# Third layer: GpSimd computes the second half of the low part of the eight query weight blocks

## The chip, the cores and the metric

The kernel runs on one core of one Trainium2 chip. The metric is the device time of one execution in microseconds (us); the time of a kernel is the median of its runs. Engines are written as in the profile: PE is TensorE, DVE is VectorE, ACT is ScalarE, POOL is GpSimd, SP is the engine whose queue issues the transfers. Times of single instructions are given from the start of the span of the profiled execution.

## What is computed

The reference is a transformer of four layers on 256 tokens of width 1024, in float32. The change lies in the third layer's attention: 16 meta tokens are put in front (T = 272), one projection gives queries, keys, values and an index, and each token attends to the 64 keys that the index ranks highest.

```python
def dsa_attention(h, w_in, q_gain, k_gain, w_out, cos, sin, topk):
    q, k, v, qi, ki, wi = jnp.split(h @ w_in, list(A_SPLITS), axis=-1)
    q = rope(rms_norm_2(q.reshape(B, T, A_Q_HEADS, HEAD_DIM), q_gain), cos, sin)
    k = rope(rms_norm_2(k.reshape(B, T, A_KV_HEADS, HEAD_DIM), k_gain), cos, sin)
    qi = rope(qi.reshape(B, T, IDX_HEADS, IDX_DIM), cos, sin)
    ...
    score = jnp.einsum('qh,qhs->qs', w_blk, jax.nn.relu(logits))
    score = jnp.where(causal, score, -jnp.inf)
    _, idx = lax.top_k(score, topk)
    ...
    p = jax.nn.softmax(s, axis=-1).astype(v_s.dtype)
    return jnp.einsum('qgrk,qkgd->qgrd', p, v_sel)
```

## The kernel before

All weights come as one stream of 391 blocks of 128 x 1024 float32 (512 KB). A block passes a ring of four slots (RING = 4) in four steps:

- SP loads it into `raw` (`load`, L2386), as soon as the slot's former block has its low part (semaphore `w_lo`), because then `raw` is no longer read;
- ACT rounds it to its high part `whi` (`split_hi`, L318 to L323, semaphore `w_hi`), once PE has done with the block that was in the slot (`w_used`);
- DVE subtracts to get the low part `wlo = raw - whi` (`split_lo`, L325 to L329, semaphore `w_lo`), three blocks ahead of PE;
- PE multiplies (`unit_mm`, L331): eight times high by high, high by low, low by high, 24 matmuls, with 128 x 272 moving columns in this layer.

Each engine has a program of its own, in an order written out by hand, and they meet at semaphores only. In this layer the list `DSA` (L88) gives the order of 17 blocks: `ki`, `qi0` to `qi3`, `dk0`, `dk1`, `dv0`, `dv1`, `dq0` to `dq7` (index key, index queries, keys, values, queries). They have the numbers 0 to 16 here. `dsa_pe`, `dsa_act`, `dsa_dve`, `dsa_pool` and the loop in the SP program (L2407) go through the list once:

- PE: the block's matmuls, then small steps on the block before, `first(i - 1)`: for a value block three transposes (L1828 to L1830), which wait for its evacuation; for a query block six matmuls for the norm (L1821).
- ACT: high part of block i + 3, evacuation of a query block (L1987), its square and norm.
- DVE: evacuation of the other blocks (L2048), low part of block i + 3 (L328), key norms (L2056), the sine half of the rotary embedding of block i - 2 (L2067), in blocks 5 to 8 the sum of the index scores (L2095), from block 9 on the search for the 64 largest scores (L2210, L2212, 20 steps for the two token tiles).
- SP: for block i its "swap", four transfers that exchange halves of heads, from the evacuated block (or the normed key) into `yr` (L1790), which L2067 waits for; and the load of block i + 7. The swap of a key block comes after the load that stands in the next place of the loop.
- POOL: the cosine half (L2188) of each block, after its evacuation or key norm, and the sum of the halves of the block two before (L2165), which waits for L2067.

After the list come the attention's scores (L919), the masked maxima on DVE (L966), the exponentials on ACT (L975), the transposes of the weights (L844) and the products with the values (L937).

The SP loop, which matters most here:

```python
for i in range(len(DSA)):
    if i == 15:
        dsa_swap_sp(sp, 15)
        dsa_swap_sp(sp, 16)
    elif i < 15 and rope_of(i) is not None and DSA[i][0] != "dk":
        dsa_swap_sp(sp, i)
    load(n0 + lead + i)
    if i >= 1 and DSA[i - 1][0] == "dk":
        dsa_swap_sp(sp, i - 1)
```

Of the kernel before, what the change touches and what calls it, by code (L numbers as in the profile page):

```python
# [21 lines left out]
ALU = mybir.AluOpType  # L22
ACT = mybir.ActivationFunctionType
AX = mybir.AxisListType
F32 = mybir.dt.float32
# [22 lines left out]
RING = 4  # L48
AHEAD = RING - 1
UNIT = DC * P  # L50
# [10 lines left out]
START = {}  # L61
# [96 lines left out]
def program(nc, stream, xT, metaT, gains, consts, relh, decay, out):  # L158
    with ExitStack() as ctx:
# [3 lines left out]
        def sem(name):  # L163
            return ctx.enter_context(nc.semaphore(name))

        def sems(names):
            return [sem(name) for name in names.split()]
# [83 lines left out]
        def const(name):  # L251
            a, b = CCOL[name]
            return c_t[:, a:b]
# [11 lines left out]
        def hidden_at(t, at, cols):  # L265
# [11 lines left out]
        consts_cast, bias_set, stored = sems("consts_cast bias_set stored")  # L277
        w_loaded = sems("w_loaded0 w_loaded1 w_loaded2 w_loaded3")
        w_hi, w_lo, w_used, evac = sems("w_hi w_lo w_used evacuated")
        u_hi, u_lo, squares, acc_done, stat_ready, rstd_ready = sems(  # L280
            "u_hi u_lo squares acc_done stat_ready rstd_ready")
        u2_hi, u2_lo = sems("u2_hi u2_lo")
# [42 lines left out]
        def split_lo(dve, n, w=UNIT):  # L325
            s = n.mod(RING)
            dve.wait_ge(w_hi, (n + 1).value())
            dve.tensor_tensor(wlo[:, s, 0:w], raw[:, s, 0:w], whi[:, s, 0:w].bitcast(F32),  # L328
                              ALU.subtract).then_inc(w_lo, 1)  # L329
# [34 lines left out]
        def u_chunk(norm):  # L364

            return lambda i: (u_lo, 8 * norm + i + 1)
# [1385 lines left out]
        def dsa_bank(i):  # L1752
            return bank[(BSTART["ki"] + i) % 4 if i < 15 else i - 9]
# [38 lines left out]
        def dsa_pe(pe):  # L1792
            n0, b0 = START["ki"], BSTART["ki"]

            def unit(i):
                pe.wait_ge(evac, b0 + i - 3)
                if i >= 4:
                    name, j = DSA[i - 4]
                    if name in RFIRST:
                        pe.wait_ge(y_rstd, RFIRST[name] + j + 1)  # L1800
                    elif name == "dv":
                        pe.wait_ge(v_stored, VFIRST["dv"] + j + 1)
                    elif name == "ki":
                        pe.wait_ge(wi_done, 4)
                if i == 15:
                    pe.wait_ge(ix_relu, 24)
                unit_mm(pe, At(n0 + i), dsa_bank(i)[:, 0:T], uhi, ulo, WHOLE, x=u_chunk(BETWEEN) if i == 0 else None)
                if i == 0:
                    norm_pe(pe, BETWEEN, WHOLE)
# [223 lines left out]
        def dsa_dve(dve, link):  # L2033
# [66 lines left out]
            for i in range(len(DSA)):  # L2100
                if 5 <= i < 9:
                    if i == 5:
                        dve.wait_ge(ix_clear, 2)
                    index(i - 5)
                if DSA[i][0] not in ("qi", "dq"):
                    unit(i)
                if i < 15:
                    split_lo(dve, At(n0 + i + AHEAD))
                if i >= 1 and DSA[i - 1][0] == "dk":
                    normed(i - 1)  # L2110
                if i >= 2 and DSA[i - 2][0] != "dk":
                    second(i - 2)
                if i == 1:
                    weights(0)
                if 1 <= i < 5:
                    x2_dve(dve, 2 * (i - 1))
                    x2_dve(dve, 2 * (i - 1) + 1)
                for n in range(2 * TOPK_STEPS * (i - 9) // 8, 2 * TOPK_STEPS * (i - 8) // 8):
                    if n >= 0:
                        topk_step(dve, link, n // TOPK_STEPS, n % TOPK_STEPS)  # L2120
                if i >= 2 and DSA[i - 2][0] == "dk":
                    second(i - 2)
# [30 lines left out]
        def dsa_rope(i):  # L2153
            name, j = DSA[i]
            first = {"ki": 4 * T, "qi": 0, "dk": K0, "dq": Q0}[name]
            return scr[:, first + j * T:first + j * T + T]

        def dsa_pool(pool):
            units = [i for i in range(len(DSA)) if rope_of(i) is not None]

            def add(o):
                pool.wait_ge(y_sin, o + 1)
                pool.wait_ge(y_cos, o + 1)
                dst = dsa_rope(units[o])
                pool.tensor_tensor(dst, dst, mc[:, o % 2, :], ALU.add).then_inc(y_turned, 1)  # L2165

            def gather(t):
                pool.wait_ge(y_turned, ROPED["dq"] + 4 * t + 4)
                pool.tensor_copy(tailq[:, 64 * t:64 * t + 64].rearrange("p (c n) -> p c n", n=META),
                                 q_all[:, 4 * t:4 * t + 4, 256:T]).then_inc(t_gather, 1)  # L2170

            for o, i in enumerate(units):
                if o >= 2:
                    add(o - 2)
                    pool.wait_ge(y_turned, o - 1)
                if o == ROPED["dq"] + 6:
                    gather(0)
                if DSA[i][0] == "dk":
                    pool.wait_ge(y_norm, rms_of(i) + 1)
                    y = y2[:, rms_of(i) % 2, :]  # L2180
                else:
                    pool.wait_ge(evac, BSTART["ki"] + i + 1)
                    y = dsa_slot(i)
                if DSA[i][0] == "ki":
                    pool.wait_ge(ki_copied, 16)
                if DSA[i][0] == "dq":
                    pool.wait_ge(q_tables, 2)
                pool.tensor_tensor(mc[:, o % 2, :], y, cosg if DSA[i][0] == "dq" else const("cos"), ALU.mult).then_inc(y_cos, 1)  # L2188
            add(len(units) - 2)
            add(len(units) - 1)  # L2190
            gather(1)
# [183 lines left out]
        @block.sync  # L2375
        def _(sp):
            sp.dma_start(g_t[:, :], gains).then_inc(gains_loaded, 16)
            for i in range(4):
                if i == 2:
                    sp.dma_start(raw[:, 0, :], stream[0]).then_inc(w_loaded[0], 16)  # L2380
                sp.dma_start(h[:, 2 * i:2 * i + 2, FIRST], xT[:, 2 * i:2 * i + 2, :]).then_inc(x_loaded[i], 16)
            for s in range(1, RING):
                sp.dma_start(raw[:, s, :], stream[s]).then_inc(w_loaded[s], 16)
            sp.dma_start(c_t[:, :], consts).then_inc(consts_loaded, 16)
            sp.dma_start(h[:, :, 0:META], metaT).then_inc(meta_loaded, 16)
            def load(n):  # L2386
                sp.wait_ge(w_lo, n - RING + 1)
                sp.dma_start(raw[:, n % RING, :], stream[n]).then_inc(w_loaded[n % RING], 16)

            def loads(first, end):  # L2390
                with sp.Fori(first // RING, end // RING) as it:
                    for s in range(RING):
                        sp.wait_ge(w_lo, it * RING + (s - RING + 1))
                        sp.dma_start(raw[:, s, :], stream[bass.ds(it * RING + s, 1)].rearrange("a p n -> (a p) n")).then_inc(
                            w_loaded[s], 16)

            lead = AHEAD + RING
            mix0 = START["mix"] + lead
            for n in range(RING, mix0):
                load(n)  # L2400
            for j, (kind, i) in enumerate(MIX):
                load(mix0 + j)
                if kind == "m":
                    mix_swap_sp(sp, i // 2, i % 2)
            again = -(-(mix0 + len(MIX)) // RING) * RING
            for n in range(mix0 + len(MIX), again):
                load(n)  # L2407
            n0 = START["ki"]
            first = n0 // RING * RING
            loads(again, first)  # L2410
            for n in range(first, n0 + lead):
                load(n)
# [9 lines that stand above are left out]
            n = n0 + lead + len(DSA)  # L2422
            again = -(-n // RING) * RING
            for n in range(n, again):
                load(n)
            loads(again, UNITS // RING * RING)
            for n in range(UNITS // RING * RING, UNITS):
                load(n)
            for m in range(DC):
                sp.wait_ge(evac, BSTART["dn3"] + m + 1)  # L2430
                sp.dma_start(out[:, m, :], h[:, m, META:T]).then_inc(stored, 16)
            sp.wait_ge(stored, 16 * DC)
# [269 lines left out]
```

## Time and profile before

| | |
|---|---|
| median of 3 runs | 1272.98 us (1271.99 to 1273.52) |
| the profiled execution | 1271.43 us |
| its span, first to last instruction | 1269.6 us |
| TensorE's mean granted clock | 0.997 of full speed |
| PE busy | 1247.4 us (98%) |
| PE's weight loads busy | 1201.8 us (95%) |
| DVE busy | 801.1 us (63%) |
| ACT busy | 732.7 us (58%) |
| POOL busy | 368.2 us (29%) |

The span is the time from the first to the last instruction; the execution is some 2 us longer. Busy shares are averages over the whole program. The 17 blocks of the third layer and the attention behind them lie between about 628 and 730 us.

### The profile page before, as it was taken

How to read it: one execution, taken by the hardware profiler on the slowest of the kernel's cores; microseconds unless marked ns; L12 is line 12 of the kernel's file. 1: busy time of each engine (PE TensorE's matmuls, PEld its weight loads, DVE VectorE, ACT ScalarE, POOL GpSimd, SP SyncE). 2: the span in 40 equal slices, each digit the busy share in tenths (PEclk: the TensorE clock that was granted, in tenths of full speed). 3: DMA queues.
4: the chain of work that ended last, by engine and by line, in shares of the span. 5: the costliest groups of instructions: out<-in, count | busy, mean ns of one | idle time of the engine just before them, and what ended most of it. 6: DMA issues, size and time to landing. Idle time of an engine off the chain costs nothing.

```text
span 1269.6 us, 28119 instructions
## 1 busy us (share of the span) xinstructions
PE 1247.4 (98%) x10218; PEld 1201.8 (95%) x10218; DVE 801.1 (63%) x1417; ACT 732.7 (58%) x1368; POOL 368.2 (29%) x413
## 2 busy tenths in 40 slices
PE   6999999999999999999999899999999999999999
PEld 6988999999998999999989599999999889999999
DVE  5687755556577655556699975555447766655444
ACT  6566666654455566666566854444446776544433
POOL 2011344421000144431133037760001220678100
PEclk9999999999999999999999899999999999999999
DMA  7542565566665465666555055555556433655654
GB/s 269 177 137 83 189 193 182 185 203 205 206 189 161 134 196 182 184 183 216 181 165 152 13 167 186 168 182 182 170 164 195 152 128 115 187 185 187 197 188 154
DMA packets 65766, 218.76 MB, mean 172 GB/s; under 512 B 9152, under 2 KB 13456, under 8 KB 65552
## 3 DMA queue, kind: packets, MB, share of 16 engines
q1 hardware_dynamic: 63344, 210.99, 52.9%
q10 hardware_dynamic: 2336, 6.58, 1.7%
q8 instruction: 59, 0.97, 0.3%
q14 instruction: 27, 0.22, 0.1%
HBM read 214.04 MB, written 1.08 MB: 169 GB/s over the span
## 4 chain that ended last, share of the span: by engine, by line
PE 78%; issue 10%; POOL 4%; DVE 4%; ACT 3%; DMA 1%; POOLq 0%; ACTq 0%; SPq 0%; DVEq 0%
PE bank L344 23%; PE bank L346 22%; PE bank L345 22%; POOL scratch L590 1%; POOL scratch L588 1%; PE bank L937 1%; DVE wlo L328 1%; PE bank L922 1%; POOL alo L592 1%; PE bank L919 1%; PE bank L1171 1%; DVE scratch L578 1%; ACT ahi L563 1%; PE bank L844 1%; ACT prob L975 1%
## 5 line engine op out<-in xcount | busy, mean ns | idle before, releaser
L328 DVE TENSOR_TENSOR wlo<-raw,whi 128x1024 fp32r<-128x1024 f32 (+1 forms) x391 | 479.8, 1228 | 163.3 <-ACT whi L323 162.5
L344 PE MATMUL bank<-uhi,whi 128*128 128x256 f32 (+1 forms) x1824 | 525.2, 288 | 11.2 <-DVE wlo L328 10.2
L346 PE MATMUL bank<-uhi,wlo 128*128 128x256 f32 (+1 forms) x1824 | 517.6, 284 | 0.0
L345 PE MATMUL bank<-ulo,whi 128*128 128x256 f32 (+1 forms) x1824 | 517.0, 283 | 0.0
L323 ACT ACTIVATE whi<-raw 128x1024 fp32r<-128x1024 f32 (+1 forms) x391 | 407.6, 1045 | 183.6 <-PE bank L346 175.4
L344 PEld LDWEIGHTS bank<-uhi,whi 128*128 128x128 f32 x1824 | 344.8, 189 | 19.4 <-issue 16.7
L346 PEld LDWEIGHTS bank<-uhi,wlo 128*128 128x128 f32 x1824 | 345.1, 189 | 0.0
L345 PEld LDWEIGHTS bank<-ulo,whi 128*128 128x128 f32 x1824 | 343.8, 188 | 0.5
L344 PE MATMUL bank<-ahi,whi 128*128 128x256 f32 (+1 forms) x1168 | 332.9, 285 | 0.4 <-DVE wlo L328 0.4
L346 PE MATMUL bank<-ahi,wlo 128*128 128x256 f32 (+1 forms) x1168 | 330.8, 283 | 0.0
L345 PE MATMUL bank<-alo,whi 128*128 128x256 f32 (+1 forms) x1168 | 330.4, 283 | 0.0
L344 PEld LDWEIGHTS bank<-ahi,whi 128*128 128x128 f32 x1168 | 220.4, 189 | 2.6 <-issue 1.4
L346 PEld LDWEIGHTS bank<-ahi,wlo 128*128 128x128 f32 x1168 | 220.6, 189 | 0.0
L345 PEld LDWEIGHTS bank<-alo,whi 128*128 128x128 f32 x1168 | 219.7, 188 | 0.3
L626 POOL TENSOR_TENSOR scratch<-scratch 128x272 f32<-128x272 f32 (+1 forms) x64 | 96.9, 1514 | 25.4 <-DVE scratch L615 25.4
L425 POOL TENSOR_TENSOR sum_of_squares<-sum_of_squares,scratch 128x256 f32<-128x256 f32 (+1 forms) x48 | 42.8, 892 | 180.8 <-ACT scratch L402 176.6
L605 ACT ACTIVATE ahi<-scratch 128x272 f32 (+1 forms) x64 | 27.2, 426 | 92.9 <-DVE scratch L615 92.9
L615 DVE SCALAR_TENSOR_TENSOR scratch<-bank,rstd 128x272 f32<-128x272 f32 (+1 forms) x64 | 27.7, 433 | 82.5 <-PE bank L346 80.4
L425 POOL TENSOR_TENSOR sum_of_squares<-scratch 128x256 f32<-128x256 f32 (+1 forms) x8 | 6.9, 862 | 242.8 <-ACT scratch L402 236.4
L578 DVE TENSOR_TENSOR scratch<-bank,scratch 128x256 f32<-128x256 f32 x44 | 18.6, 424 | 85.3 <-POOL scratch L590 85.3
L592 POOL TENSOR_TENSOR alo<-scratch,ahi 128x256 f32 x44 | 43.4, 985 | 53.1 <-ACT ahi L563 53.1
L588 POOL TENSOR_TENSOR scratch<-scratch 128x256 f32<-128x256 f32 x44 | 32.4, 736 | 86.9 <-ACT scratch L560 86.9
(287 smaller groups left out, 1220.6 us busy)
## 6 DMA issues: line engine op xcount, KB each, us to landing
raw<-stream SPq DMA_DIRECT2D x391, 512.0 KB, 3.7
scratch<-decay ACTq DMA_DIRECT2D x8, 416.0 KB, 3.8
scratch<-relh ACTq DMA_DIRECT2D x8, 384.0 KB, 3.6
scratch<-scratch SPq DMA_DIRECT2D x60, 34.0 KB, 2.4
constants<-consts SPq DMA_DIRECT2D x1, 1300.0 KB, 10.7
h<-xT SPq DMA_DIRECT2D x4, 256.0 KB, 5.2
out<-h SPq DMA_DIRECT2D x8, 128.0 KB, 3.4
scratch<-scratch SPq DMA_DIRECT2D x16, 16.0 KB, 3.0
```

The lines of the kernel that those rows point to most:

```text
L323: act.activation(whi[:, s, 0:w], raw[:, s, 0:w], ACT.Copy).then_inc(w_hi, 1)
L328: dve.tensor_tensor(wlo[:, s, 0:w], raw[:, s, 0:w], whi[:, s, 0:w].bitcast(F32), ALU.subtract).then_inc(w_lo, 1)
L344: pe.matmul(dst, hi, a, start=first and i == 0, stop=False)
L345: pe.matmul(dst, hi, b, start=False, stop=False)
L346: mm = pe.matmul(dst, lo, a, start=False, stop=last and i == chunks - 1)
L425: pool.tensor_tensor(acc[:, cols], first, sq_all[:, m, cols], ALU.add).then_inc(acc_done, 1)
L578: dve.tensor_tensor(mval[:, j, cols], bank[(b0 + 2 * j + 1).mod(4)][:, 0:width(cols)], tgate[:, j, cols], ALU.mult).then_inc(evac, 1)
L588: pool.tensor_tensor(tgate[:, j, cols], gate[:, j, cols], egate[:, j, cols], ALU.mult).then_inc(t_ready, 1)
L592: pool.tensor_tensor(hidden_at(alo_t, At(j, it, 2), cols), mval[:, j, cols], hidden_at(ahi_t, At(j, it, 2), cols).bitcast(F32), ALU.subtra ...
L605: act.activation(hidden_at(ahi_t, At(j, it, 4), cols), gate[:, j % 2, cols], ACT.Square).then_inc(a_hi, 1)
L615: dve.scalar_tensor_tensor(out=gate[:, j % 2, cols], in0=bank[(b0 + j).mod(4)][:, 0:width(cols)], scalar=0.0, in1=rstd[:, 0, cols], op0=AL ...
L626: pool.tensor_tensor(mval[:, j % 2, cols], gate[:, j % 2, cols], gate[:, j % 2, cols], ALU.mult).then_inc(a_sq, 1)
```

## The change

A new semaphore `w_lo_half` and a function `half_lo_pool`. For the eight query blocks (`half_of`: places 9 to 16 of the list) DVE's L328 computes the columns 0 to 511 of the low part, and POOL the columns 512 to 1023. POOL does `dq0` and `dq1` directly behind the cosine half of `dk1`, and `dq2` to `dq7` behind the cosine halves of `dq0` to `dq5`. PE waits for both halves before such a block's matmuls. `load` waits for both halves before it overwrites a slot in which such a block was.

```diff
         w_hi, w_lo, w_used, evac = sems("w_hi w_lo w_used evacuated")
+        w_lo_half = sem("w_lo_half")
...
                 if i == 15:
                     pe.wait_ge(ix_relu, 24)
+                if half_of(i):
+                    pe.wait_ge(w_lo_half, i - DQ0 + 1)
                 unit_mm(pe, At(n0 + i), dsa_bank(i)[:, 0:T], uhi, ulo, WHOLE, x=u_chunk(BETWEEN) if i == 0 else None)
...
                 if i < 15:
-                    split_lo(dve, At(n0 + i + AHEAD))
+                    split_lo(dve, At(n0 + i + AHEAD), UNIT // 2 if half_of(i + AHEAD) else UNIT)
...
+        DQ0 = DSA.index(("dq", 0))
+
+        def half_of(i):
+            return DQ0 <= i < DQ0 + 8
+
+        def half_lo_pool(pool, j):
+            n = START["ki"] + DQ0 + j
+            s, c = n % RING, UNIT // 2
+            pool.wait_ge(w_hi, n + 1)
+            pool.tensor_tensor(wlo[:, s, c:], raw[:, s, c:], whi[:, s, c:].bitcast(F32), ALU.subtract).then_inc(w_lo_half, 1)
...
                 pool.tensor_tensor(mc[:, o % 2, :], y, cosg if DSA[i][0] == "dq" else const("cos"), ALU.mult).then_inc(y_cos, 1)
+                if DSA[i] == ("dk", 1):
+                    half_lo_pool(pool, 0)
+                    half_lo_pool(pool, 1)
+                if DSA[i][0] == "dq" and DSA[i][1] < 6:
+                    half_lo_pool(pool, DSA[i][1] + 2)
...
             def load(n):
                 sp.wait_ge(w_lo, n - RING + 1)
+                if half_of(n - RING - START["ki"]):
+                    sp.wait_ge(w_lo_half, n - RING - START["ki"] - DQ0 + 1)
                 sp.dma_start(raw[:, n % RING, :], stream[n]).then_inc(w_loaded[n % RING], 16)
```

**POOL, around the key and the first query blocks.** Before (L2188 is the cosine half, L2165 the sum; the first two rows are `dk0`'s cosine half and the sum of `qi3`):

```order
L2188 TENSOR_TENSOR scratch<-scratch,constants 128x272 [waits y_norm,y_turned]
L2165 TENSOR_TENSOR scratch<-scratch 128x272 [waits y_cos,y_sin]
L2188 TENSOR_TENSOR scratch<-scratch,constants 128x272 [waits y_norm,y_turned]
L2165 TENSOR_TENSOR scratch<-scratch 128x272 [waits y_cos,y_sin]
L2188 TENSOR_TENSOR scratch<-scratch 128x272 [waits q_tables,evacuated,y_turned]
L2165 TENSOR_TENSOR scratch<-scratch 128x272 [waits y_cos,y_sin]
```

and with the change (L2202 is the cosine half, L2179 the sum, L2170 the new half block):

```order
L2202 TENSOR_TENSOR scratch<-scratch,constants 128x272 [waits y_norm,y_turned]
L2179 TENSOR_TENSOR scratch<-scratch 128x272 [waits y_cos,y_sin]
L2202 TENSOR_TENSOR scratch<-scratch,constants 128x272 [waits y_norm,y_turned]
L2170 TENSOR_TENSOR wlo<-raw,whi 128x512 [waits w_hi] x2
L2179 TENSOR_TENSOR scratch<-scratch 128x272 [waits y_cos,y_sin]
L2202 TENSOR_TENSOR scratch<-scratch 128x272 [waits q_tables,evacuated,y_turned]
L2170 TENSOR_TENSOR wlo<-raw,whi 128x512 [waits w_hi]
```

The first two half blocks stand behind `dk1`'s cosine half and in front of `dk0`'s sum; each later one stands behind a sum and a cosine half, which have waits of their own.

**SP, from the load of block 11 on.** Before (L2388 is a load, L1790 a swap's four transfers; the first swap is `dk0`'s, the second `dk1`'s, the third `dq0`'s):

```order
L2388 DMA raw<-stream 128x1024 [waits w_lo] x3
L1790 DMA scratch<-scratch 32x272 [waits y_sin,y_norm]
L1790 DMA scratch<-scratch 32x272 x3
L2388 DMA raw<-stream 128x1024 [waits w_lo]
L1790 DMA scratch<-scratch 32x272 [waits y_sin,y_norm]
L1790 DMA scratch<-scratch 32x272 x3
L2388 DMA raw<-stream 128x1024 [waits w_lo]
L1790 DMA scratch<-scratch 32x272 [waits y_sin,evacuated]
```

and with the change (L2409 is a load, L1791 a swap):

```order
L2409 DMA raw<-stream 128x1024 [waits w_lo] x2
L2409 DMA raw<-stream 128x1024 [waits w_lo_half,w_lo]
L1791 DMA scratch<-scratch 32x272 [waits y_sin,y_norm]
L1791 DMA scratch<-scratch 32x272 x3
L2409 DMA raw<-stream 128x1024 [waits w_lo_half,w_lo]
L1791 DMA scratch<-scratch 32x272 [waits y_sin,y_norm]
L1791 DMA scratch<-scratch 32x272 x3
L2409 DMA raw<-stream 128x1024 [waits w_lo_half,w_lo]
L1791 DMA scratch<-scratch 32x272 [waits y_sin,evacuated]
```

The order is the same; eight loads, those of blocks 13 to 20, now wait for POOL too, and the swaps stand behind them in the same queue.

## Rows read from the trace of the kernel before

**Rows 1.** The page: busy time of each engine over the span.

```profile
PE 1247.4 (98%) x10218; PEld 1201.8 (95%) x10218; DVE 801.1 (63%) x1417; ACT 732.7 (58%) x1368; POOL 368.2 (29%) x413
```

**Rows 2.** Windows: stretch; length, busy us of PE, PEld, DVE, ACT, POOL; clock; DMA.

```profile
699.30:706.20 6.90, 5.27 (x26) 3.41 (x28) 6.73 (x35) 6.71 (x30) 1.95 (x3) 0.51 0.00 1
```

**Rows 3.** Chain that ended last, 694 to 703: start, us, what.

```profile
695.72 1.34 PE bank L1821 x12
...
697.94 0.25 DVE prob L966
...
702.58 0.48 PE bank L844
```

**Rows 4.** Timeline of DVE, blocks 5 to 8: start, us, line, out<-in [idle before].

```profile
643.23 1.79 DVE L328 TENSOR_TENSOR wlo<-raw,whi 128x1024 fp32r<-128x1024 f32 x1
...
651.33 0.88 DVE L2095 SCALAR_TENSOR_TENSOR scratch<-scratch,wi 128x272 f32<-128x272 f32 x2
...
662.85 0.49 DVE L2056 SCALAR_TENSOR_TENSOR scratch<-scratch,gain_columns 128x272 f32<-128x272 f32 x1
663.26 0.43 DVE L2067 TENSOR_TENSOR scratch<-scratch,constants 128x272 f32<-128x272 f32 x1
663.77 2.59 DVE L2095 SCALAR_TENSOR_TENSOR scratch<-scratch,wi 128x272 f32<-128x272 f32 x4
```

**Rows 5.** Timeline of DVE, query blocks.

```profile
671.90 1.23 DVE L328 TENSOR_TENSOR wlo<-raw,whi 128x1024 fp32r<-128x1024 f32 x1 [1.04 <-ACT whi L323]
...
687.46 1.54 DVE L328 TENSOR_TENSOR wlo<-raw,whi 128x1024 fp32r<-128x1024 f32 x1
...
692.28 0.44 DVE L2067 TENSOR_TENSOR scratch<-scratch 128x272 f32<-128x272 f32 x1
...
694.67 0.44 DVE L2067 TENSOR_TENSOR scratch<-scratch 128x272 f32<-128x272 f32 x1
```

**Rows 6.** Timeline of PE: the transposes of `dv1`.

```profile
669.17 0.27 PE L1828 MATMUL bank<-constants,scratch 128*16 128x128 f32 x1
```

**Rows 7.** Timeline of ACT: evacuations of `dq1`, `dq2`, high part of block 17.

```profile
672.73 0.40 ACT L1987 ACTIVATE scratch<-bank 128x272 f32<-128x272 f32 x1 [0.93 <-PE bank L346]
...
676.42 0.40 ACT L1987 ACTIVATE scratch<-bank 128x272 f32<-128x272 f32 x1 [0.92 <-PE bank L346]
...
685.65 1.04 ACT L323 ACTIVATE whi<-raw 128x1024 fp32r<-128x1024 f32 x1
```

**Rows 8.** Timeline of POOL: cosine halves of `qi1` and `dk1`.

```profile
643.10 0.84 POOL L2188 TENSOR_TENSOR scratch<-scratch,constants 128x272 f32<-128x272 f32 x1
...
663.48 0.85 POOL L2188 TENSOR_TENSOR scratch<-scratch,constants 128x272 f32<-128x272 f32 x1 [3.13 <-DVE scratch L2056]
```

**Rows 9.** Timeline of SP's queue: issue of a load, and of `dk0`'s swap.

```profile
639.26 0.58 SPq L2388 DMA_DIRECT2D raw<-stream  x1
...
658.46 2.41 SPq L1790 DMA_DIRECT2D scratch<-scratch  x4
```

**Rows 10.** Source L1790, 660.0 to 660.9, then 640 to 700: from issue to landing.

```profile
DMA to landing us min/median/max: 2.0/2.2/2.4
...
DMA to landing us min/median/max: 1.8/2.5/3.6
```

**Rows 11.** Groups by line and form: xcount, busy us, mean ns, idle before.

```profile
L592 POOL TENSOR_TENSOR alo<-scratch,ahi 128x256 f32 x44 | 43.4, 985 | 53.1 <-ACT ahi L563 53.1
L588 POOL TENSOR_TENSOR scratch<-scratch 128x256 f32<-128x256 f32 x44 | 32.4, 736 | 86.9 <-ACT scratch L560 86.9
L990 POOL TENSOR_TENSOR scratch<-scratch,constants 128x128 f32<-128x128 f32 x32 | 18.4, 608 | 73.0 <-DMA scratch<-decay 73.0
L2188 POOL TENSOR_TENSOR scratch<-scratch 128x272 f32<-128x272 f32 x8 | 6.2, 770 | 6.9 <-issue 6.5
L328 DVE TENSOR_TENSOR wlo<-raw,whi 128x1024 fp32r<-128x1024 f32 x384 | 474.0, 1235 | 162.8 <-ACT whi L323 162.0
L328 DVE TENSOR_TENSOR wlo<-raw,whi 128x640 fp32r<-128x640 f32 x7 | 5.7, 819 | 0.5 <-ACT whi L323 0.5
```

## The prediction

> **What bounds the kernel now.** The page comes first: PE is busy 98% of the span and DVE 63% [rows 1], so DVE's work is worth something only where PE waits for it. In the query blocks PE does not wait at all: one block with its small steps follows the other every 3.7 us, as ACT's evacuations show, each right behind PE (672.73 and 676.42) [rows 7]. The next view is the chain of waits behind the last block. PE has the first scores and the last norm matmuls done by 697.1, but the chain leaves PE there, goes over DVE's first masked maximum at 697.94 and ACT, and is back on PE with the transposes at 702.58 [rows 3]. DVE was late there, because its search for the 64 largest scores ends just before 697.94. From the timeline of DVE the reader sees that it is full in this stretch except for one wait of 1.04 us for ACT's high part at 671.90 [rows 5]. PE's scores were ready at 695.7 [rows 3], so a faster DVE could give 2.2 us and no more.
>
> **What the change saves on DVE.** A block of 1024 columns takes 1.235 us, one of 640 takes 0.819 [rows 11]; the line through them gives 0.68 us for 512, so each half saves 0.55 us, eight of them 4.4 us. Most of it does not get through: behind each block DVE soon waits for ACT's next high part, which follows PE's pace. The last such wait would be block 17, whose high part ends at 685.65 + 1.04 = 686.69 [rows 7] where DVE now takes it at 687.46 [rows 5]. With the full width and POOL not in the way it would end near 687.9 instead of 689.0, and the chain would come forward by about 1 us. That is the whole gain if nothing else moves.
>
> **What it costs on POOL.** The trace has no two-input instruction of 512 columns on POOL. The nearest rows: 128 columns 0.608, 256 columns 0.736 (L588) or 0.985 (L592), 272 columns 0.770 [rows 11]. The flattest line (from 128 to 256) gives 0.99 us, twice L592 gives 1.97; the steepest of the clean rows (0.770 - 0.736 over 16 columns) gives 1.28, twice L588 gives 1.47. I take 1.4, as it lies between the two that are nearest in kind, and keep 1.0 and 2.0 for the range. POOL has room for eight of these.
>
> **What it costs in SP's queue.** This is the part that decides. `load(13)` used to wait for DVE's low part of `dq0` alone, and `dk0`'s swap went out behind it at 658.46 [rows 9]. Now it also waits for POOL's half of `dq0`, and that stands behind POOL's cosine half of `dk1`, which waits for DVE's L2056 [rows 8]. The shorter L328 in front of it brings DVE's L2056 from 662.85 to 662.3 [rows 4], so the cosine half runs from 663.0 to 663.8, the half of `dq0` to 665.2, of `dq1` to 666.6. So `load(13)` goes out at 665.2, and the swap, behind the load's issue of 0.58, at 665.8 [rows 9]. A swap's last transfer is issued 1.8 us after its first (2.41 less 0.59) and lands 2.2 us later (1.8 to 3.6) [rows 10]: 4.0 us in all, so it has landed at 669.8. DVE's L2067 for `dk0`, at 663.26 before [rows 4], waits for exactly this: **a hole of almost 7 us on DVE**, and L2067 6.5 us later.
>
> What is queued behind it on DVE: four L2095 (1.8 us at two per 0.88) and the evacuation of `dv1` (0.4) [rows 4]. It now ends at 670.2 + 1.8 + 0.4 = 672.4. PE's transposes of `dv1` wait for it; they were at 669.17 [rows 6]. **PE stands still for 3.2 us**, and everything that follows PE's pace (evacuations by ACT, high parts) is 3.2 us later.
>
> **Then a ring forms.** POOL's half of query block j releases a load; behind the load stands the swap of block j - 2; L2067 waits for that swap, POOL's sum for L2067, then come a cosine half and the half of block j + 2. Its length is 0.6 + 4.0 + 0.4 + 0.8 + 0.8 + 1.4 + 0.15 for the handovers = 8.15 us for two blocks, against 2 x 3.7 = 7.4 of PE. It starts from `dq1`'s evacuation, 672.73 + 0.40 + 3.2 = 676.3 [rows 7]: cosine half 677.1, half of `dq3` 678.5, of `dq5` 686.7, of `dq7` 694.8. Behind this stand the load and the swap of `dq5`, landed at 694.8 + 0.6 + 4.0 = 699.4 or a little later, 699.6 with DVE's own work in between. L2067 for `dq5` was at 694.67 [rows 5]: 4.9 us later. The other strand (`dq2`, `dq4`, `dq6`) brings `dq4`'s L2067 from 692.28 to 696.0 [rows 5], 3.7 later; two search steps on (2.4 us) DVE is at 698.4, so this strand does not bind. What DVE has left behind `dq5`'s L2067 is unchanged, so the first masked maximum comes at 697.94 + 4.9 = 702.9. PE's scores come at 695.7 + 3.2 + 0.3 for a short wait on POOL's half of `dq6`, and are ready first.
>
> **The sum.** +4.9 us on the chain. TensorE's granted clock was at its lower level, 1.2 GHz, from 699.3 to 706.2 [rows 2], where PE had only small matmuls and waits. PE will now be idle some 4 us longer before the same work, and I add 0.5 us for a longer part of it at that level (between -0.5 and +1.5). Together +5.4 us: 1276.8 on the profiled execution's 1271.43. The median of the runs lies 1.55 above that execution, so **1278.4 us** against 1272.98. 0.2%, which is about what a measurement of this kernel can tell from no change, is 2.5 us.
>
> One rule is weighed here. When POOL ran its L2188 at 643.10 [rows 8], DVE's L328 beside it took 1.79 us [rows 4], against the mean of 1.235 [rows 11]. The Trainium skill, "GPSIMD Engine Reference", section "Performance versus the Vector engine", puts a two-input float32 operation at about 2.6 GpSimd cycles an element of its 1.2 GHz clock. As an estimate by that page, 256 more columns than L588's 736 ns cost 0.55 us, the half block 1.29, and the sum would be 0.4 us lower. Its section "Specifications" says that GpSimd shares its SBUF interfaces with VectorE and contends with DVE instructions of two SBUF inputs; the two rows at 643 agree with it, and this speaks against the change.
>
> **Rivals.**
>
> *The chain shortens, no hole (ends on the other side), 1272 us, 3%.* This is the 1 us above. It decides by POOL's first half block: if it ended before about 658, `load(13)` would not be late. Against it: its place behind `dk1`'s cosine half, which waits for an instruction that DVE cannot finish before 662.7.
>
> *The hole is made up, 1275.4 us, 11%.* If the half blocks take 1.0 us and the swaps land in 3.6, the ring is 7.35 us and keeps PE's pace. Then block 17's high part binds: 686.69 + 3.2 = 689.9 against 687.46 before [rows 5, 7], +2.4 us at the maximum. The time is 1272.98 + 2.4.
>
> *Contention, 1280.8 us, 16%.* POOL and DVE take turns, as the rows at 643 show [rows 4, 8]; the half block then costs 2.0 us. Four of them lie in a row on the strand above (`dq0`, `dq3`, `dq5`, `dq7`): 4 x 0.6 = +2.4 on the forecast. For it: DVE is full. Against it: DVE's search reads one tensor, and L2188 took 0.77 beside it [rows 11].
>
> *The clock falls in the hole, 1281.2 us, 15%.* PE's hole of 3.2 us is followed by large matmuls. If the clock went to 1.2 GHz for as long as it did at 699.3 (6.9 us [rows 2]), it would cost at most 3.4 us of PE's pace, and about 2.8 of it would reach the ring through `dq1`'s evacuation. The Trainium skill, "TensorE: Matmul & The Clock Gate", section "What's actually happening", says that an idle PE is set to 1.2 GHz and a busy one back to 2.4.
>
> **How the numbers follow.** My forecast has 55%, with its own range of 1276.3 to 1280.3 (half block 1.2 to 1.7, clock term). The range for 8 times in 10 reaches into the two slow rivals and down to the made-up hole: 1275.4 to 1282.6. Faster by over 0.2% (below 1270.4): 2%, a part of the first rival. Within 0.2% (to 1275.5): 11%, the rest of it and most of the second. Slower: 87%.
>
> **What would show it.** In the changed profile: DVE's L2067 for `dk0` idle about 6.5 us before it, released by a transfer; PE idle about 3 us before `dv1`'s transposes; SP's load of block 13 waiting for POOL's half block; L2067 for `dq4` and `dq5` waiting for transfers; the first L966 near 703; nothing changed before 656 or, apart from the shift, after 730. I am wrong if DVE does not wait for `dk0`'s swap, if the swaps of the query blocks land before DVE asks for them, or if PE's scores come later than DVE's maxima.

## The result, and the profile after

The changed kernel takes 1281.99 us (median of 6 runs, 1281.40 to 1282.47) against 1272.83 for the kernel before on the same chip: 9.2 us more, ratio 1.0071 with a 95% interval of 1.0061 to 1.0081. The forecast was +5.4 us and a range up to 1282.6. The sign and the order of events were as predicted; the size was not: 3.8 us are missing, and the time lies near the upper end of the range, which had been drawn to take in two slower rivals.

In the traces, the distance between two rows measures the damage without the rest of the program. DVE's low part of block 5 (643.23 [rows 4]) and the first two low parts behind the attention:

```profile
726.54 2.35 DVE L328 TENSOR_TENSOR wlo<-raw,whi 128x1024 fp32r<-128x1024 f32 x2
```

are 83.31 us apart in the kernel before. The timeline of DVE in the changed kernel has the same two instructions 92.50 us apart, which is 9.19 more and so all of the change:

```profile
644.55 1.79 DVE L329 TENSOR_TENSOR wlo<-raw,whi 128x1024 fp32r<-128x1024 f32 x1
...
737.05 2.35 DVE L329 TENSOR_TENSOR wlo<-raw,whi 128x1024 fp32r<-128x1024 f32 x2
```

This distance is called **the stage** below. It leaves out that this execution reached block 5 1.32 us later than the one of before. Where a time of after is compared with one of before, 1.32 has been taken off.

The page shows PE still at 98%, with 4.6 us more of busy time than in [rows 1], and DVE 1.2 us below it although it was spared 4.4:

```profile
PE 1252.0 (98%) x10218; PEld 1206.5 (94%) x10218; DVE 799.9 (62%) x1417; ACT 733.0 (57%) x1368; POOL 379.7 (30%) x421
```

The waits between 650 and 710 (who waited for what: us in all, times, longest) name two new holes on PE and one new reason on DVE:

```profile
PE bank L1831 <- DVE scratch L2051: 3.4, 1, 3.4
PE bank L345 <- POOL wlo L2170: 2.4, 1, 2.4
DVE scratch L2070 <- DMA scratch<-scratch: 10.0, 5, 6.9
```

SP's queue shows where the first hole comes from. The issue of three loads ends at 666.77, because the last of them, `load(13)`, waits for POOL; `dk0`'s swap follows it:

```profile
652.97 13.80 SPq L2409 DMA_DIRECT2D raw<-stream  x3
666.86 2.41 SPq L1791 DMA_DIRECT2D scratch<-scratch  x4
```

POOL's timeline has the half blocks (L2170). One takes 1.28 us, also beside DVE's search; the one at 694.23 takes 2.25:

```profile
665.07 2.55 POOL L2170 TENSOR_TENSOR wlo<-raw,whi 128x512 fp32r<-128x512 f32 x2
...
689.01 1.29 POOL L2170 TENSOR_TENSOR wlo<-raw,whi 128x512 fp32r<-128x512 f32 x1
...
694.23 2.25 POOL L2170 TENSOR_TENSOR wlo<-raw,whi 128x512 fp32r<-128x512 f32 x1
```

DVE's timeline answers to [rows 4, 5]:

```profile
663.05 0.67 DVE L329 TENSOR_TENSOR wlo<-raw,whi 128x512 fp32r<-128x512 f32 x1
...
671.07 0.44 DVE L2070 TENSOR_TENSOR scratch<-scratch,constants 128x272 f32<-128x272 f32 x1 [6.88 <-DMA scratch<-scratch]
671.43 2.20 DVE L2098 SCALAR_TENSOR_TENSOR scratch<-scratch,wi 128x272 f32<-128x272 f32 x4
...
675.56 1.92 DVE L2218 TENSOR_TENSOR scratch<-scratch,constants 64x128 f32<-64x128 f32 x2
...
689.37 1.09 DVE L2234 TENSOR_SCALAR scratch<-scratch 128x272 f32<-128x272 f32 x1
...
693.80 1.54 DVE L329 TENSOR_TENSOR wlo<-raw,whi 128x1024 fp32r<-128x1024 f32 x1
...
695.74 1.04 DVE L2070 TENSOR_TENSOR scratch<-scratch 128x272 f32<-128x272 f32 x1 [0.39 <-DMA scratch<-scratch]
...
704.55 0.44 DVE L2070 TENSOR_TENSOR scratch<-scratch 128x272 f32<-128x272 f32 x1 [1.00 <-DMA scratch<-scratch]
...
707.81 0.35 DVE L967 CUSTOM_DVE_ANT_0 prob<-bank,scratch 128x128 f32<-128x128 f32 x1
```

The reader sees two things here. The rotations (L2070) wait for transfers, as the prediction said. And some instructions that do not wait are longer than their like: L2234 took 0.30 us before, the pair of L2218 0.48, L2070 otherwise 0.44. Each of them lies beside a half block of POOL. Together with a low part that takes 1.04 us for 0.69 (at 685.69) they lose 0.79 + 1.44 + 0.60 + 0.35 = 3.2 us, which is why DVE's busy time fell by 1.2 and not by 4.4. This second thing is missing from the forecast's sum.

PE stands still before `dv1`'s transposes and runs at half its clock behind that hole, as the windows show (length, busy us of PE, PEld, DVE, ACT, POOL, granted clock). Before, the clock was low only at [rows 2]. Now it is low three times: 674.1 to 677.5, 698.0 to 701.4 (right behind the second hole), and 711.7 to 718.5, which is the old stretch:

```profile
674.03 0.28 PE L1831 MATMUL bank<-constants,scratch 128*16 128x128 f32 x1 [3.38 <-DVE scratch L2051]
```

```profile
674.10:677.50 3.40, 3.40 (x17) 3.40 (x18) 3.31 (x5) 2.28 (x5) 2.91 (x3) 0.51 0.02 5
698.00:701.40 3.40, 3.40 (x18) 3.40 (x17) 1.77 (x7) 0.00 (x0) 1.71 (x2) 0.51 0.67 202
711.70:718.50 6.80, 6.05 (x29) 4.28 (x30) 6.63 (x32) 6.29 (x26) 1.94 (x3) 0.50 0.01 4
```

Last, the chain that ends at the first masked maximum. It answers to [rows 3], where it went over PE's scores to 697.06 and then to DVE. Now PE is not on it at all between 692.6 and 708; it is the ring of half blocks, swaps and rotations:

```profile
694.27 2.21 POOL wlo L2170
...
698.47 1.25 POOL wlo L2170
...
702.04 2.42 DMA scratch<-scratch
...
704.55 0.44 DVE scratch L2070
...
707.81 0.25 DVE prob L967
```

The first maximum is 8.55 us late (707.81 - 1.32 - 697.94), and 0.6 more is lost up to the end of the stage. PE waits 2.40 us for a half block and runs at the lower clock behind it, but its first scores come at 705.14, ahead of DVE.

### The profile page after: what moved, and what is told of

Its sections match the earlier page's. It is cut to its first block, busy times and chain, and to the rows that moved or that the text cites. A ratio compares the mean times of both kernels' runs of the same rounds, so it can differ in the third digit from the quotient of the medians.

```text
span 1280.2 us, 28142 instructions
## 1 busy us (share of the span) xinstructions
PE 1252.0 (98%) x10218; PEld 1206.5 (94%) x10218; DVE 799.9 (62%) x1417; ACT 733.0 (57%) x1368; POOL 379.7 (30%) x421
## 3 DMA queue, kind: packets, MB, share of 16 engines
HBM read 214.04 MB, written 1.08 MB: 168 GB/s over the span
## 4 chain that ended last, share of the span: by engine, by line
PE 73%; issue 10%; DVE 6%; POOL 5%; ACT 3%; DMA 1%; SPq 0%; POOLq 0%; ACTq 0%; DVEq 0%
PE bank L345 22%; PE bank L347 21%; PE bank L346 21%; DVE wlo L329 2%; POOL scratch L591 1%; POOL scratch L589 1%; PE bank L938 1%; DMA scratch<-scratch 1%; POOL alo L593 1%; PE bank L923 1%; PE bank L1172 1%; DVE scratch L579 1%; PE bank L920 1%; ACT ahi L564 1%; POOL wlo L2170 1%
## 5 line engine op out<-in xcount | busy, mean ns | idle before, releaser
L329 DVE TENSOR_TENSOR wlo<-raw,whi 128x1024 fp32r<-128x1024 f32 (+2 forms) x391 | 475.6, 1217 | 162.6 <-ACT whi L324 161.6
```

## The experiments

Two theories stood against each other. **The queue theory** is the prediction's: the loads wait for POOL, the swaps stand behind the loads, and holes follow. **The contention theory**: a half block on POOL and certain instructions of DVE cannot run side by side, so the work moved to POOL comes back as lost time on DVE. Results give the median against the kernel before, measured beside it (1273.20 from 13 runs for "Swaps of the keys first", "All swaps first", "The wait without the work" and "The work without the wait"; 1273.21 from 28 runs for the others), and the stage of the one profiled execution against 83.31.

**Swaps of the keys first.** In the changed kernel SP issues `dk0`'s and `dk1`'s swaps ahead of the load instead of behind it:

```diff
-                load(n0 + lead + i)
                 if i >= 1 and DSA[i - 1][0] == "dk":
                     dsa_swap_sp(sp, i - 1)
+                load(n0 + lead + i)
```

> The changed kernel, but in SP's queue the swaps of dk0 and dk1 stand ahead of the load of the same place in the loop, not behind it. Queue theory (the swap of dk0 was caught behind the load that waits for POOL's half): DVE's hole of 6.9 us at L2070 and PE's hole of 3.4 us before the transposes of dv1 are gone, and with them the stretch of TensorE at its lower clock behind it. The ring of half block, load, swap, sum stays for the query blocks, so 1274 to 1276 us. Contention theory (POOL's half blocks slow DVE down and PE waits for them): the holes have little part in the loss, and it stays over 1279 us.

Measured: 1279.71 (1278.19 to 1280.62, 4 runs), ratio 1.0053 [1.0036, 1.0070], +6.5 us, stage +6.8. DVE's timeline shows that the hole of 6.88 is gone, and that four instructions which took 2.59 us [rows 4] take 4.38 beside two half blocks of POOL. The ring further on still waits, 2.21 us at the last rotation:

```profile
664.86 4.38 DVE L2098 SCALAR_TENSOR_TENSOR scratch<-scratch,wi 128x272 f32<-128x272 f32 x4 [0.56 <-ACT scratch L1974]
...
702.46 0.44 DVE L2070 TENSOR_TENSOR scratch<-scratch 128x272 f32<-128x272 f32 x1 [2.21 <-DMA scratch<-scratch]
```

Taking the first and largest hole away gives back only 2.7 of 9.2 us. The queue theory had expected more than twice as much. A new hole is part of the reason: PE now waits 2.66 us for a half block (until 684.30), and its matmuls behind that run at the lower clock up to about 688.

**All swaps first.** In addition every load from block 13 on goes out one place later, so that no swap stands behind a load that waits for POOL:

```diff
-                load(n0 + lead + i)
                 if i >= 1 and DSA[i - 1][0] == "dk":
                     dsa_swap_sp(sp, i - 1)
+                if i != 6:
+                    load(n0 + lead + i - (i > 6))
-            n = n0 + lead + len(DSA)
+            n = n0 + lead + len(DSA) - 1
```

> The changed kernel, but every load from block 13 on stands one place later in SP's queue, so that no swap is behind a load that waits for a half block which is not there yet. Queue theory: holes and ring are both gone, DVE keeps its 0.55 us a block as far as ACT's high parts let it, 1271.5 to 1273.5 us. Contention theory: about 2 to 3 us of lost DVE time stay (DVE instructions that took 0.5 to 0.8 us longer beside a half block), 1275 to 1277 us.

Measured: 1275.92 (1274.78 to 1278.72, 10 runs), ratio 1.0023 [1.0014, 1.0033], +2.7 us, stage +4.5. No rotation waits for a transfer any more. Two things are left. One is turn-taking, as the timelines of DVE and of POOL show:

```profile
688.11 1.54 DVE L329 TENSOR_TENSOR wlo<-raw,whi 128x1024 fp32r<-128x1024 f32 x1
689.57 1.50 DVE L2070 TENSOR_TENSOR scratch<-scratch 128x272 f32<-128x272 f32 x1
```

```profile
688.52 2.25 POOL L2170 TENSOR_TENSOR wlo<-raw,whi 128x512 fp32r<-128x512 f32 x1
```

POOL's half block starts at 688.52, while DVE is in L329. It ends at 690.77, which is 1.28 after 689.49, about where L329 lets go. DVE's rotation starts at 689.57 and ends at 691.07, 0.30 after POOL's end. The times are as if neither did anything while the other ran, to within 0.2 us.

The other is PE's wait for the half of `dq6`. Behind it PE ran at the lower clock without a pause, and DVE then waited for ACT, which had waited for PE:

```profile
PE bank L345 <- POOL wlo L2170: 2.8, 2, 2.4
690.50:697.00 6.50, 5.97 (x27) 6.00 (x27) 5.99 (x20) 0.81 (x2) 4.03 (x6) 0.50 0.71 181
698.70 0.17 DVE L2065 TENSOR_SCALAR scratch<-scratch 128x4 f32<-128x4 f32 x1 [1.86 <-ACT scratch L1945]
```

The first masked maximum is 4.1 us late (702.13 - 0.05 - 697.94), and 1.86 of it is this wait. The other executions need not share it: the four of ten whose mean granted clock was 1.000 took 1274.8 to 1275.4 us, the six at 0.996 to 0.999 took 1275.8 to 1278.7. The profiled one had 0.997.

**The order alone.** The kernel before with the SP order of the last experiment and no half blocks, as a control (same diff).

> The kernel before with only SP's order of e2_all_swaps_first: every load from block 13 on goes out one place later, the swaps ahead of it; no half block on GpSimd. If the 2.7 us that e2_all_swaps_first stood above before are contention, this order alone costs nothing: 1271.5 to 1274.5, within 0.2% of before, first masked maximum near 698. If part of the 2.7 us is the later loads, this stands 1 to 3 us above before, and the trace shows the high parts of the query blocks waiting for a transfer.

Measured: 1272.79 (1271.74 to 1275.23, 11 runs), ratio 0.9998 [0.9989, 1.0007], stage +0.01. Later loads cost nothing; what the last experiment stood above before is due to the half blocks and the waits for them.

**The wait without the work.** All waits and the order of the changed kernel, but DVE computes whole low parts and POOL only clears one column of a buffer of its own and signals:

```diff
-                    split_lo(dve, At(n0 + i + AHEAD), UNIT // 2 if half_of(i + AHEAD) else UNIT)
+                    split_lo(dve, At(n0 + i + AHEAD))
...
-            pool.tensor_tensor(wlo[:, s, c:], raw[:, s, c:], whi[:, s, c:].bitcast(F32), ALU.subtract).then_inc(w_lo_half, 1)
+            pool.memset(idle_t[:, j:j + 1], 0.0).then_inc(w_lo_half, 1)
```

> All semaphores and the order of the changed kernel, but DVE makes the full low part, and POOL in the place of each half block only sets one column of a buffer of its own and signals. Queue theory: the load of block 13 still waits for POOL's place behind the cosine half of dk1, so DVE's hole at L2070 is still 5.5 to 6.5 us and PE's about 3; the ring is shorter than PE's pace without the 1.3 us of work; 1277 to 1279 us. Contention theory: nothing is contended for, 1273 us.

Measured: 1279.59 (1278.87 to 1281.22, 4 runs), ratio 1.0056 [1.0039, 1.0073], +6.4 us, stage +7.2. DVE waits for `dk0`'s swap, and PE stands behind it:

```profile
669.58 0.44 DVE L2071 TENSOR_TENSOR scratch<-scratch,constants 128x272 f32<-128x272 f32 x1 [5.81 <-DMA scratch<-scratch]
```

```profile
672.55 0.28 PE L1832 MATMUL bank<-constants,scratch 128*16 128x128 f32 x1 [2.77 <-DVE scratch L2052]
```

So the queue theory's mechanism is real and large by itself. The hole on PE is again followed by the lower clock (0.51 from 672.7 to 676.2), and some 1.0 us of the stage is turn-taking with a cosine half and a sum on POOL (673.11 and 674.63), which now meet a rotation (1.00 us for 0.43) and the causal additions (0.94 for 0.48).

**The work without the wait.** The kernel before, and POOL at the same eight places subtracts 512 columns of constants into a buffer that nobody reads:

```diff
+                if DSA[i] == ("dk", 1):
+                    for j in range(2):
+                        pool.tensor_tensor(idle_t[:, 512 * j:512 * j + 512], c_t[:, 0:512], c_t[:, 512:1024], ALU.subtract)
+                if DSA[i][0] == "dq" and DSA[i][1] < 6:
+                    j = DSA[i][1] % 2
+                    pool.tensor_tensor(idle_t[:, 512 * j:512 * j + 512], c_t[:, 0:512], c_t[:, 512:1024], ALU.subtract)
```

> The kernel before, in which POOL at the places of the eight half blocks subtracts 512 columns of constants into a buffer that nobody reads; no engine waits for it and DVE does all the low parts. Queue theory: 1273 to 1274.5 us, since only the instructions of DVE beside them get longer. Contention theory: most of the loss is here, over 1277 us.

Measured: 1279.79 (1278.79 to 1280.53, 4 runs), ratio 1.0052 [1.0035, 1.0069], +6.6 us, stage +6.6. Nobody waits for these instructions, and they cost as much as the waits. DVE's timeline gives the bill; two of the same instructions before come first:

```profile
669.36 0.48 DVE L2199 TENSOR_TENSOR scratch<-scratch,constants 64x128 f32<-64x128 f32 x2
...
683.28 0.30 DVE L2215 TENSOR_SCALAR scratch<-scratch 128x272 f32<-128x272 f32 x1
```

```profile
666.12 4.68 DVE L2096 SCALAR_TENSOR_TENSOR scratch<-scratch,wi 128x272 f32<-128x272 f32 x4
...
672.55 1.79 DVE L329 TENSOR_TENSOR wlo<-raw,whi 128x1024 fp32r<-128x1024 f32 x1
674.37 1.92 DVE L2206 TENSOR_TENSOR scratch<-scratch,constants 64x128 f32<-64x128 f32 x2
677.34 2.11 DVE L329 TENSOR_TENSOR wlo<-raw,whi 128x1024 fp32r<-128x1024 f32 x1
...
686.01 2.00 DVE L329 TENSOR_TENSOR wlo<-raw,whi 128x1024 fp32r<-128x1024 f32 x1
...
690.38 1.08 DVE L2222 TENSOR_SCALAR scratch<-scratch 128x272 f32<-128x272 f32 x1
...
696.82 1.51 DVE L2068 TENSOR_TENSOR scratch<-scratch 128x272 f32<-128x272 f32 x1
```

Against the same instructions before (2.59, 1.21, 0.48, 1.23, 1.23, 0.30, 0.43) these are 2.09 + 0.58 + 1.44 + 0.88 + 0.77 + 0.78 + 1.08 = 7.6 us. DVE's one idle stretch of 1.04 us [rows 5] takes up its part, and 6.6 remain: the whole loss. PE's clock has no part in it: it stays at 1.00 up to 702.5, behind the last of these instructions. It is 0.95 us for each of the eight instructions of 1.28. The search's own instructions, MAX8 and MATCH_REPLACE8, lose nothing beside POOL (0.41 to 0.45 as ever), and where POOL's instruction meets them it costs DVE nothing; so the mean is not 1.28.

**One input instead of two.** The same with a copy of 512 columns in place of the subtraction:

```diff
-                    pool.tensor_tensor(idle_t[:, 512 * j:512 * j + 512], c_t[:, 0:512], c_t[:, 512:1024], ALU.subtract)
+                    pool.tensor_copy(idle_t[:, 512 * j:512 * j + 512], c_t[:, 0:512])
```

> e4_work_without_wait with a copy of 512 columns (one SBUF input) on GpSimd in place of the subtraction (two inputs), at the same eight places; nobody waits for it. If only a GpSimd instruction with two inputs holds VectorE up, the time is before's, 1272 to 1274, DVE's four L2095-like instructions take 1.8 us as before and none of the copies is stretched. If any long GpSimd instruction does, it stands about as far above before as e4 (5 to 7 us), less in proportion if the copies are shorter than 1.28 us.

Measured: 1273.86 (1273.20 to 1275.61, 11 runs), ratio 1.0007 [0.9998, 1.0016], stage +1.1. The median would pass for no change, and for the theory that only two inputs collide. The trace says otherwise. A copy takes half as long as the subtraction, and DVE is held up beside it as well:

```profile
664.43 3.31 DVE L2096 SCALAR_TENSOR_TENSOR scratch<-scratch,wi 128x272 f32<-128x272 f32 x4
...
690.25 0.84 DVE L2068 TENSOR_TENSOR scratch<-scratch 128x272 f32<-128x272 f32 x1
```

```profile
684.14 0.61 POOL L2195 COPY idle_t<-constants 128x512 f32<-128x512 f32 x1
689.19 1.61 POOL L2195 COPY idle_t<-constants 128x512 f32<-128x512 f32 x1
```

DVE's losses are 0.72 + 0.76 + 0.09 + 0.10 + 0.41 = 2.1 us; the idle 1.04 takes half of them, and 1.1 is left in the stage. Copies of half the length cost little over a quarter, partly since a short copy is soon done when such an instruction starts (the one at 684.14 costs 0.10 us): the low parts that took 1.79 to 2.11 us beside the subtractions now take 1.21 to 1.32. (The four weighted sums took 2.59 at this place before, not the 1.8 that the expectation says.) Both branches of the expectation missed: collisions are there, but the loss is not in proportion to the length.

**The last four blocks only.** All swaps first, and half blocks for `dq4` to `dq7` alone (`half_of` from DQ0 + 4, POOL's half blocks of `dq0` to `dq3` left out, the waits counted from there). This was also the candidate for a kernel faster than before.

> The change with the swaps ahead of the loads (e2_all_swaps_first) and half blocks on GpSimd for the last four query blocks only. Contention theory: half of DVE's saving (2.2 us) against four collisions of about 0.9 us and PE's wait for the half of the seventh query block: 1273.5 to 1276. Theory that the dk part carries the loss (four key instructions 1.8 to 4.4 us beside two half blocks in a row, a hole on PE behind them): with those gone it is 1271 to 1273.5, at or below before.

Measured: 1274.00 (1272.49 to 1275.85, 11 runs), ratio 1.0010 [1.0001, 1.0019], stage +3.2; the profiled execution is the slowest of the eleven. The median lies in the contention theory's range, but only 0.5 us above the border to the other branch, and the interval reaches from 0.1 to 2.4 us above before. So the two branches are not decided; by the medians most of the loss does go with the first four blocks (+2.7 us with all eight). It does not beat the kernel before. In the profiled execution DVE saves 2.2 us in its low parts and loses 2.0 beside the half blocks, and PE waits for the half block of `dq6`, which POOL makes between 688.30 and 690.54, stretched as ever by the full block of DVE beside it:

```profile
689.34 1.50 DVE L2070 TENSOR_TENSOR scratch<-scratch 128x272 f32<-128x272 f32 x1
```

```profile
PE bank L345 <- POOL wlo L2170: 1.9, 1, 1.9
```

Behind that wait PE's clock was 0.50 from 691.9 to 695.3. This execution is the only one of the eleven with a mean clock of 0.996; the ten others had 0.999 or 1.000 and took 1272.5 to 1275.5 us. Its stage stands for it alone.

**The half block ahead of the sum.** All swaps first, and POOL makes the half of query block j + 2 ahead of the sum and the cosine half that it stood behind, so that PE gets it sooner:

```diff
             for o, i in enumerate(units):
+                if DSA[i][0] == "dq" and DSA[i][1] < 6:
+                    half_lo_pool(pool, DSA[i][1] + 2)
                 if o >= 2:
                     add(o - 2)
...
-                if DSA[i][0] == "dq" and DSA[i][1] < 6:
-                    half_lo_pool(pool, DSA[i][1] + 2)
```

> e2_all_swaps_first with GpSimd's half of query block j + 2 ahead of the sum of block j - 1's rotation instead of behind the cosine half of block j, so that PE does not wait for the half blocks. If PE's waits of 2.4 to 2.8 us for the half blocks carry e2's remaining loss, this comes to 1272.5 to 1274.5. If DVE's own losses beside the half blocks carry it, the time stays at 1275 to 1277 with PE's waits for L2170 gone; later sums could add waits on DVE or PE's scores.

Measured: 1277.47 (1275.96 to 1277.97, 6 runs), ratio 1.0032 [1.0020, 1.0044], +4.3 us, stage +4.2. PE no longer waits for L2170 at all, and the kernel is 1.5 us slower by the median than with those waits (the stages are 4.2 and 4.5). Three half blocks now meet the four DVE instructions that sum the index scores:

```profile
665.18 5.41 DVE L2098 SCALAR_TENSOR_TENSOR scratch<-scratch,wi 128x272 f32<-128x272 f32 x4 [0.56 <-ACT scratch L1974]
```

The experiment changed two things at once: it took PE's waits away and added 1.0 us of collisions there (5.41 for 4.38). What it does show is the price of the collisions alone. The chain to the first maximum now lies on DVE from 684 on; DVE loses 2.82 + 0.58 + 1.44 + 0.89 + 0.78 + 0.79 + 1.07 = 8.4 us beside half blocks, is spared 4.4, and the difference of 4.0 is nearly the stage's 4.2. How the second experiment's loss divides between the waits and the collisions it does not show. The time even left the upper branch of what was expected.

Together: the waits alone cost 6.4 us, the work alone 6.6, both together with what DVE is spared 9.2. They overlap: a DVE that waits for a swap has no instruction for POOL to hold up, and the four L2098 of the changed kernel run behind the hole, when POOL has long done its half blocks, in 2.20 us instead of 4.38. So the changed kernel pays mostly for the queue and the clock behind the holes; the collisions step in as soon as the queue is put right.

## Why the prediction was right, and where it was wrong

**DVE's gain** held: a low part of 512 columns takes 0.67 to 0.69 us where 0.68 was taken. That it would hardly get through held too.

**POOL's half block** was taken at 1.4 us; it measures 1.28. Here the Trainium skill, "GPSIMD Engine Reference", section "Performance versus the Vector engine", was nearer: its 2.6 cycles an element had given 1.29 as an estimate, and the trace agrees with it.

**The hole** held nearly to the tenth. The swap was to land at 669.8 and L2070 starts at 669.75 (671.07 - 1.32); its wait is 6.88 us ("almost 7"), PE's 3.38 (3.2). Two small errors cancelled in the first: the half block was 0.1 us shorter, the swap 0.2 us longer. The four weighted sums behind it were taken at 1.8 us, though the forecast's own row has 2.59 beside POOL [rows 4]; they took 2.20.

**The ring** formed as described, and its ends are the chain's. Its size is the step that failed: `dq5`'s rotation is 8.6 us late (704.55 - 1.32 - 694.67), not 4.9. The missing 3.7 us came in two portions, and the third point says what lengthened the laps:

- *The start*: `dq1`'s evacuation ends at 678.20, not 676.3. Of these 1.9 us, PE's hole and the steps around it give 0.3, and 1.5 is PE's pace at 1.2 GHz for 3.4 us behind the hole: from the transposes to the evacuation 5.09 us (679.12 - 674.03) instead of 3.56 (672.73 - 669.17). The prediction had this as a rival of its own ("the clock falls in the hole", 15%) with twice the stretch and 2.8 us. It happened, at half the size. The Trainium skill, "TensorE: Matmul & The Clock Gate", section "What's actually happening", says that an idle PE is set to the lower level; the trace agrees, both holes of PE (3.38 and 2.40) are followed by it.
- *The laps*: the half of `dq3` ends 1.8 us later than forecast, of `dq5` 2.3, of `dq7` 3.6 (699.71 - 1.32 against 694.8). The two laps are 8.6 and 9.4 us instead of 8.15.
- *What lengthened the laps*: first the swaps. From a swap's first issue to the rotation that waits for it 4.73 and 4.93 us go by (686.91 - 682.18, 695.74 - 690.81), where 4.0 was taken; a transfer lands after 2.3 to 3.3 us (median 2.8) and not 2.2 [rows 10]. Why they land later is open. Then, in the second lap, one collision: DVE's rotation of `dq3` takes 1.04 us instead of 0.44, beside POOL's half of `dq6`. That half takes 2.25 instead of 1.28, but is not on the path itself. Shorter half blocks and load issues give some 0.2 us a lap back.

**Contention** was named, weighed as a rule and then left out of the sum with 16% for it as a rival. The rival priced it wrongly: as a half block of 2.0 us instead of 1.4, which lengthens POOL's side. The price is on DVE's side, 0.95 us for each of eight half blocks where nothing waits for them, against the 0.55 that a half block saves there. In the changed kernel itself it came to 3.2 us, of which only the 0.60 of `dq3`'s rotation lies on the last laps' path. The row that should have carried the sum is L328's 1.79 at 643.23 [rows 4] against 1.235 [rows 11]: 0.56 us lost beside an instruction of 0.84. The argument against it, that the search reads one tensor, was right for MAX8 and MATCH_REPLACE8; but the low parts, the four weighted sums, the rotation and the causal additions lie between them, and there are enough of those. The Trainium skill, same "GPSIMD Engine Reference", section "Specifications", names DVE instructions with two SBUF inputs or in a mode that uses both ports; the first group agrees with every two-input row above. TENSOR_SCALAR with its one input was held up as well (1.09 for 0.30), and it is the faster kind of one-input instruction here: 272 columns in 0.30 us against 0.44 of MAX8.

**PE** was to wait 0.3 us for the half of `dq6`; it waited 2.40. By the forecast's own strand this half would have ended at 691.5; it ended at 695.2 (694.23 + 2.25 - 1.32). It stands behind the rotation of `dq2`, which is 5.0 us later than before (692.09 - 1.32 - 685.74) without a wait of its own for a transfer, and is itself stretched.

**The clock term** of +0.5 held about: from the first maximum to the end of the stage 0.6 us are lost. The stretch at the lower level is no longer than before (6.8 us, 6.9 before), but it ends 10.7 us behind the first maximum instead of 8.3 and so covers PE work that had run at the full clock.

The rivals without a hole and with a hole that is made up are refuted by [6.88 <-DMA] and by the growing lateness of the halves. That the time still fell inside the range is partly luck: the range owed its upper end to the two slow rivals, and of these the clock came at half its price and contention by another path than the one priced.

What stays open: the medians of "All swaps first" and "The last four blocks only" lie 1.8 and 2.4 us below what their profiled stages say. The mean clocks of the other executions, given there, point to the lower clock behind PE's wait as the difference, but no trace of those executions shows it. And that the clock costs 1.5 us is a difference of two arrival times, not an experiment that kept the clock up.

## What to carry to other kernels

Before moving elementwise work from DVE to POOL, list which DVE instructions will lie beside it: if they read two tensors from SBUF, take the moved work as running in DVE's time, and expect a gain only beside waits and DVE instructions of the search's kind. A new wait in a queue that issues transfers in order must be priced by what stands behind it, and by the engine that waits for that, here a load that nobody needed soon and a swap that everybody needed. When two such costs are suspected, run each alone: here each alone looked like the whole.

## What had not been expected of the hardware

The turn-taking is complete, and per instruction: a subtraction on POOL that starts inside a DVE subtraction takes 2.25 us instead of 1.28, DVE's next one 1.50 instead of 0.43, and the ends fit one after the other to within 0.2 us. One-input copies on POOL take part in it (1.61 instead of 0.61).

A hole of 3.38 us and one of 2.40 us on PE were each followed by 3.4 us at a granted clock of 0.51, in the middle of large matmuls. With all swaps first, a hole of 2.41 us was followed by about 6 us at 0.50 (691.0 to 697.0), though PE was busy throughout: one block's 24 matmuls took 5.6 us instead of 3.1. In the kernel before, PE had no such hole before the softmax, and the clock stayed at 1.00 up to 699.

Executions of the same code differ before the change is reached: block 5 comes 0.05 us (all swaps first) to 2.34 us (work without the wait) later than in the kernel before. In the first 20 us PE takes up its full pace at different times: between 14 and 15 us it has 11 matmuls in the kernel before and 6 in the changed one. Over 9 us of effect that matters little, over 1 us it is the whole question, and a distance between two instructions of one trace removes it. Such a distance is still that of one execution, and the clock behind a wait can make it unlike the others'.
